# Adding the last 32 value rows of tile 2 beside the build of the second dense matrix

### Which function is being tuned?

```python
def peer_block(xt):                                      # 128 tokens
    q = (xt @ w_query).reshape(t, 8, 2, 128)             # 8 heads, two half keys
    s = einsum('thpk,pek->thpe', q, sub_keys)            # 128 scores a half
    s_a, i_a = top_k(s[:, :, 0], 16)
    s_b, i_b = top_k(s[:, :, 1], 16)
    top_s, pos = top_k((s_a[..., :, None] + s_b[..., None, :]).reshape(t, 8, 256), 16)
    idx = ...                                            # i_a * 128 + i_b at pos
    g = softmax(top_s)
    act = gelu(einsum('thkd,td->thk', u_tab[idx], xt))   # 128 u rows a token
    return einsum('thk,thkd->td', g * act, v_tab[idx])   # 128 v rows a token
```

### What was edited?

The v rows of heads 6 and 7 of tile 2 (`Z_LATE` = 96 and up) are added in steps (24, 2) to (25, 1), two a step, and are gathered one step ahead (the first three some steps earlier). Their diagonals lie in two buffers over the sub-keys of layer 0's place in `keys`, the gates of tile 2 over `bmod`. The build starts two steps earlier, and VectorE makes the second one-hot factor of every second group, not of every fourth. The top-k of an item always comes two items ahead, but for item 25, which does those of 26 and 27; before, items 14 and 18 did two.

```diff
 ITEM = {th: n for n, th in enumerate(ORDER)}
-PICKS = {n: [n + 2] for n in list(range(14)) + list(range(26, NITEM - 2))}
-PICKS.update({14: [16, 17], 15: [18], 16: [19], 17: [20], 18: [21, 22], 19: [23], 20: [24], 21: [25], 22: [26], 23: [27]})
+PICKS = {n: [n + 2] for n in list(range(24)) + list(range(26, NITEM - 2))}
+PICKS[25] = [26, 27]
 N4 = 28
 ...
 V_AT = {}
-for _i in range(PH):
+for _i in range(PH - 2):
     for _m in range(TOPK):
 ...
         V_AT[_at // TOPK, _at % TOPK] = _i * TOPK + _m
+Z_LATE = (PH - 2) * TOPK
+LATE_AT, FETCH_AT = {}, {at: [z] for at, z in V_AT.items()}
+for _j in range(2 * TOPK):
+    _at = N1 * TOPK + 2 + _j // 2
+    LATE_AT.setdefault((_at // TOPK, _at % TOPK), []).append(Z_LATE + _j)
+    _at = _at - 1 if _j >= 3 else N1 * TOPK - 8 + _j
+    FETCH_AT.setdefault((_at // TOPK, _at % TOPK), []).append(Z_LATE + _j)
 NGRP = P // 4
 ...
 for _g in range(NGRP):
-    _at = N1 * TOPK + 4 + _g // 2
+    _at = N1 * TOPK + 2 + _g // 2
     W1_AT.setdefault((_at // TOPK, _at % TOPK), []).append(_g)
-B1_ACT = [sum(i % 4 != 3 for i in range(g + 1)) for g in range(NGRP)]
+B1_ACT = [sum(i % 2 == 0 for i in range(g + 1)) for g in range(NGRP)]
 ...
         bmod = sb("bmod", [P, DEPTH, MODB])
+        gates2 = bmod[:, :, :].rearrange("p a n -> p (a n)")[:, 0:4 * TOPK]
+        diag_late = keys[:, 0, :, :]
 ...
         def gg_pre(n):
-            return gg_mem[n >= N1][:, (n % 4) * TOPK:(n % 4 + 1) * TOPK]
+            return (gg_mem[1] if n >= N1 else gates2)[:, (n % 4) * TOPK:(n % 4 + 1) * TOPK]
+
+        def diag_of(z):
+            return diag[:, z % 4, :] if z < Z_LATE else diag_late[:, z % 2, :]
 ...
                             u_row_of(n, k)
-                        if (n, k) in V_AT:
-                            v_row_of(2, V_AT[n, k])
+                        for z in FETCH_AT.get((n, k), []):
+                            v_row_of(2, z)
                         if n > N1 and k >= 4:
 ...
                     for half in range(2):
-                        ins = pe.matmul(ps[:, half, :], diag[:, z % 4, :], v_row[c][:, half * BIG:(half + 1) * BIG],
+                        ins = pe.matmul(ps[:, half, :], diag_of(z), v_row[c][:, half * BIG:(half + 1) * BIG],
                                         start=(z == 0), stop=(z == HK - 1), skip_group_check=True)
 ...
                     for k in range(TOPK):
-                        if n == N1 and k == 4:
+                        if n == N1 and k == 0:
                             pe.wait_ge(gd_w, 2 * L + 2)
 ...
                             spread_1(g)
+                        for z in LATE_AT.get((n, k), []):
+                            add_row(z)
 ...
                     act.wait_ge(w_ok, 2 * PH * L + z // TOPK + 1)
-                    if z >= 4:
+                    if z >= Z_LATE + 2:
+                        act.wait_ge(v_pe, HK * L + z - 1)
+                    elif z >= 4:
                         act.wait_ge(v_pe, HK * L + z - 3)
                     gate = gg_pre(ITEM[2, z // TOPK])[:, z % TOPK:z % TOPK + 1]
-                    act.activation(diag[:, z % 4, :], ident[:], ACT.Copy, scale=gate).then_inc(dg_in, 1)
+                    act.activation(diag_of(z), ident[:], ACT.Copy, scale=gate).then_inc(dg_in, 1)
 ...
                         for g in W1_AT.get((n, k), []):
-                            if g % 4 != 3:
+                            if g % 2 == 0:
                                 one_hots_1(g)
 ...
                                 keep_1(g)
+                        for z in LATE_AT.get((n, k), []):
+                            make_diag(z)
                     if n == 28:
 ...
                     score = [sc_mem[t][:, (2 * h + a) * P:(2 * h + a + 1) * P] for a in range(2)]
-                    m = misc[n >= N4]
+                    m = misc[n >= N1 + 2]
                     wk = m[:, 0:256].rearrange("p (a n) -> p a n", a=2)
 ...
-                    m = misc[n >= N4]
+                    m = misc[n >= N1 + 2]
                     wk = m[:, 0:256].rearrange("p (a n) -> p a n", a=2)
 ...
                         dve.wait_ge(w1_ps, NGRP * L + g - 2)
-                    if g % 4 == 3:
+                    if g % 2:
                         dve.tensor_tensor(ab1[g % 3][:, 1], iota128[:, :].unsqueeze(1).to_broadcast([P, 4, P]),
 ...
                             softmaxes(1)
-                        if (n, k) == (N1, 1):
+                        if (n, k) == (N1, 0):
                             gates(1)
```

More of the change, by code:

```diff
@@ L1514, in other_choose @@
                     t, h = ORDER[n]
-                    onehot = misc[n >= N4]
+                    onehot = misc[n >= N1 + 2]
                     dve.tensor_scalar(poshl[:, :, 0], pos[:], 4, None, ALU.logical_shift_right)
```

### What does the profiler show before the change?

How to read it: one execution, slowest core, us unless ns; L and a number is a source line. 1 busy time by engine, 2 the same in 40 slices (tenths; PEclk the granted TensorE clock), 3 DMA queues, 4 the chain that set the end, 5 groups by cost and what they waited for, 6 DMA issues and landing times.

```text
span 3510.7 us, 27047 instructions
## 1 busy us (share of the span) xinstructions
PE 2599.2 (74%) x7540; PEld 1311.2 (37%) x7540; DVE 2477.0 (71%) x5325; ACT 881.3 (25%) x2089; POOL 1857.3 (53%) x1659
## 2 busy tenths in 40 slices
PE   8999988465564556799998495765654466899993
PEld 3546773222222223544443342322222234444441
DVE  3563447878888877766666528778898887666757
ACT  2003341011125565600000211111156566200000
POOL 0001213778777786344544106777777773445454
PEclk9999999888878878799999797888877797899996
DMA  8662015999999998599999427999999995899997
GB/s 304 239 246 90 1 58 184 332 328 338 335 321 335 350 333 310 202 392 370 404 404 393 141 101 246 343 340 348 345 339 338 335 363 183 335 385 393 399 400 295
DMA packets 295942, 1044.13 MB, mean 297 GB/s; under 512 B 30336, under 2 KB 30720, under 8 KB 295424
## 3 DMA queue, kind: packets, MB, share of 16 engines
q0 software_dynamic: 231744, 847.35, 66.2%
q1 hardware_dynamic: 64064, 195.21, 14.5%
HBM read 1040.34 MB, written 2.10 MB: 297 GB/s over the span
## 4 chain that ended last, share of the span: by engine, by line
DMA 28%; PE 25%; POOL 24%; DVE 11%; issue 10%; ACT 2%; SPq 0%; DVEq 0%; ACTq 0%; POOLq 0%
POOL r L604 16%; DMA r<-peer_v,idx 15%; POOL modb L604 8%; DMA r<-peer_u,idx 7%; PE ps L963 4%; DMA modb<-peer_v,idx 3%; PE ps L814 3%; DVE r L1461 3%; PE ps L746 2%; PE ps L756 2%; DVE ps L1593 2%; PE ps L836 2%; PE ps L983 2%; DMA modb<-peer_u,idx 2%; PE ps L764 2%
## 5 line engine op out<-in xcount | busy, mean ns | idle before, releaser
L604 POOL DMA_INDIRECT r<-peer_u,idx x768 | 863.9, 1125 | 646.4 <-DVE r L1461 278.1
L1461 DVE CUSTOM_DVE_ANT_0 r<-r 128x1024 f32<-128x1024 f32 x768 | 928.1, 1224 | 324.6 <-DMA r<-peer_u,idx 320.2
L963 PE MATMUL ps<-r 128*128 128x512 f32 x680 | 412.5, 739 | 333.1 <-DMA r<-peer_v,idx 307.0
L604 POOL DMA_INDIRECT r<-peer_v,idx x354 | 416.5, 1176 | 307.5 <-DVE ps L1593 223.8
L1035 PE MATMUL ps<-r 128*128 128x512 f32 x1152 | 505.4, 594 | 8.5 <-DMA r<-peer_v 8.5
L1035 PE MATMUL ps<-modb,r 128*128 128x512 f32 x896 | 402.1, 601 | 9.4 <-DMA modb<-peer_v 9.1
L604 POOL DMA_INDIRECT modb<-peer_u,idx x256 | 318.0, 1242 | 135.8 <-issue 72.8
L1461 DVE CUSTOM_DVE_ANT_0 modb<-modb,r 128x1024 f32<-128x1024 f32 x256 | 308.6, 1225 | 77.4 <-DMA modb<-peer_u,idx 75.1
L963 PE MATMUL ps<-modb,r 128*128 128x512 f32 x344 | 204.4, 725 | 214.3 <-DMA modb<-peer_v,idx 196.9
L963 PEld LDWEIGHTS ps<-r 128*128 128x128 f32 x680 | 135.3, 220 | 547.6 <-issue 469.4
L1035 PEld LDWEIGHTS ps<-r 128*128 128x128 f32 x1152 | 219.1, 191 | 285.8 <-issue 272.7
(11 more groups left out here) (196 smaller groups left out, 3403.0 us busy)
## 6 DMA issues: line engine op xcount, KB each, us to landing
r<-peer_v SPq DMA_DIRECT2D x144, 512.0 KB, 6.8
modb<-peer_v SPq DMA_DIRECT2D x112, 512.0 KB, 6.8
r<-w_mod POOLq DMA_DIRECT2D x20, 2048.0 KB, 8.6
r<-w_query SPq DMA_DIRECT2D x8, 2048.0 KB, 12.1
r<-w_qkv SPq DMA_DIRECT2D x6, 2048.0 KB, 11.4
r<-peer_u,idx POOLq DMA_INDIRECT x768, 6.2
r<-w_mod SPq DMA_DIRECT2D x4, 2048.0 KB, 16.1
r<-bias_in SPq DMA_DIRECT2D x3, 2048.0 KB, 11.5
```

Of the source, the lines that this page charges most:

```text
L604: pool.indirect_dma_start(out=dst, out_offset=None, in_=table, in_offset=bass.IndirectOffsetOnAxis(ap=idx[:, t, col:col + 1], axis=0)).the ...
L963: ins = pe.matmul(ps[:, half, :], diag[:, z % 4, :], v_row[c][:, half * BIG:(half + 1) * BIG], start=(z == 0), stop=(z == HK - 1), skip_gr ...
L1461: dve.tensor_tensor_reduce(u_row[c], u_row[c], hx[t], 1.0, 0.0, ALU.mult, ALU.add, out).then_inc(u_free, 1)
```

### How fast was the old version?

| | before |
|---|---|
| median of 3 runs | 3514.78 us (3499.25 to 3526.96) |
| the profiled execution's own time | 3512.52 us |
| its span in the profile | 3510.7 us |
| granted TensorE clock, mean | 0.884 |
| PE, DVE, ACT, POOL busy | 74%, 71%, 25%, 53% |
| all DMA over the span | 1044.13 MB, 297 GB/s |
| v row additions on PE, L963 (r) | 680 records, 412.5 us busy |
| DMA share, 1340 to 1360 us and 1420 to 1440 us (build) | 0.99 and 0.37 |
| chain that ended last | DMA 28%, PE 25%, POOL 24%, DVE 11%, issue 10% |

### Did it help?

Change in run time: +7.2%.

The changed kernel took 3760.99 us (median of 4 runs, 3755.36 to 3769.58) beside 3520.87 us for the kernel before (4 runs): a ratio of 1.0724, with a 95% interval of 1.0688 to 1.076. The profiled execution took 3761.26 us, with a span of 3759.4 us, 248.7 us more than before.

The account below looks back on a forecast made before the run. Transfers bound items 20 to 23, and a serial chain would bound the build: 29 us saved against 127 us lost per layer, net about +100, +200 in two layers, giving 3715 us, range 3640 to 3780.

Parts of the forecast that it names:

- Items 20 to 23 are bound by transfers: Items 20 to 23: without 32 value gathers, about 62 transfer-bound steps fall to VectorE's 1.8 us, saving 29 us per layer.
- The build turns serial: Second dense matrix's build: next u gather stands behind a value gather awaiting TensorE's row addition; +127 us per layer.
- One turn is 13.5 us: Build: one value-gather issue to the next, 13.5 us; about 15 turns and a quick first step, 205 us for 78.
- The row addition: TensorE's part of one build turn: 4 x 0.61 = 2.4 us, at the mean of the whole run.
- The other parts that move are small: Diagonals, the earlier start and the top-k of items 26 and 27: small beside the +127 us of the build.
- Net +200 us: Whole kernel: saving and serial build together, about +100 us per layer, +200 us in two layers.
- The other side: Build, u row ahead of the chain: 6.5 us a step, 104 us per build, kernel about 3510 us; no separate chance given.

### Why the kernel became slower, and what the prediction had right

**The main cause.** In the build of the second dense matrix 15 steps in each of two layers went from 4.4 to 15.0 us, and items 24 and 25, which hold the build, took 317 us more in the two layers. GpSimd issues three gathers a step in order: two value rows and the next u row. The second value gather waits until TensorE has added the row three before it, and the u gather behind it waits too, though its own slot is free. VectorE needs that u row before the next one-hots, and TensorE needs those before the next addition. One turn of this circle took 14.1 to 15.9 us in the trace, 15.0 in the mean. In each turn's wait TensorE's granted clock fell to 0.50, so that nearly all spreads in the circle ran at the lower level. With only the u gather issued one step earlier the step fell to 7.4 us and the kernel from 3761 to 3539 us, with two steps earlier to 5.6 us and 3484 us; all engines had the same work in the three kernels.

The Trainium skill, page "DMA: Bandwidth & Descriptors", section "Anatomy of one DMA", states that DMA engines do not wait on semaphores: a wait happens on the issuing sequencer, before dispatch. By that rule a gather that must wait holds up whatever is behind it on its engine; the trace agrees, with GpSimd idle 10.7 to 14.3 us ahead of each of the 15 such value gathers of layer 0 and the u gather issued 1.24 us after it.

**Point by point.** The forecast was 3715 us, in a range of 3640 to 3780; 3761 us was measured, beside 3521 us for the kernel before. (The experiments ran beside runs of the kernel before with a median of 3505 us.)

- *Items 20 to 23 are bound by transfers and would fall to VectorE's 1.8 us a step, 29 us saved a layer.* Right in kind: 64 steps took 116 us, 1.81 us each, and VectorE was busy for 93 of 100 us. The saving was 23.5 us a layer. 64 steps had taken 139.5 us before, a mean of 2.18 us a step and not the 2.27 us of the stretch that was read.
- *The build turns serial, through the u gather that stands behind a waiting value gather.* Right, shown by the runs with that gather ahead.
- *One turn is 13.5 us, and about 15 turns and a quick step are 205 us in place of 78: +127 us a layer.* The count was right: 15 turns, and one quick step of 5.4 us, the last and not the first. The turn is the term that was mis-sized: it took 15.0 us, so that the 16 steps took 229 us, and they had taken 73 us before, not 78. Items 24 and 25 as a whole lost 158.7 us a layer. In the turn, the u row took 5.2 us to land, not 4.2, which had been read from a build in which it was alone on the queue; 0.30 us between two gathers and 0.26 us ahead of the first had been left out. The row addition was priced too high, 2.4 us for 1.7 to 1.9 in two turns of three (2.7 to 3.0 in the third), which hid part of the miss. The path was a little different too: TensorE began after the first four one-hots and did both groups' spreads in one stretch, 1.04 + 3.78 us, where the forecast had 3.0 us for all the one-hots and 1.7 us for the last group's spread. That these sums nearly agree is in part luck, as the spreads ran at a clock of 0.50 or little above and the forecast had priced them at a mean of 0.70.
- *The other parts that move are small.* Right: with the moved rows put back alone, the kernel took 3489 us where the kernel before took 3505 us, 0.5% less. A step was 0.4 us shorter there, with fewer one-hots on ScalarE, and the stretch after the build 4 us shorter a layer.
- *Net +200 us.* It was +240 us. The smaller saving and the dearer build add up to more than the difference. In the traces 8 us a layer came back after the build, which was not foreseen; about 4 of them are there with the moved rows put back too, and no run isolates the rest.
- *The other side: were the u rows ahead of the chain, a step would be TensorE's, 6.5 us, and the time about 3510 us.* With the u rows two steps ahead the step was 5.6 us and the time 3484 us. The estimate had priced the spreads at a granted clock of 0.70 and an addition at 2.4 us; at the 1.00 that TensorE got there, two additions and two groups of spreads took 5.4 us.

**What the idea is worth without its fault.** With the u gathers two steps ahead the kernel took 3484 us; with the rows not moved at all, but the rest of the change kept, 3489 us. The ratios to the kernel before are 0.995 and 0.9953, with intervals that overlap. The 24 us a layer that items 20 to 23 save (115.6 against 139.6) are given back in items 24 and 25 (162.1 against 135.1 us). There TensorE is the limit: with the 32 additions kept but their gathers left out, it was busy for 98% of the build at the full clock and a step was still 5.4 us, for 4.2 us with the additions back in their old places.

### What carries over to other kernels?

Before work is moved into a stage because its transfers are idle, write down for each engine's in-order list what stands behind every new wait, and follow one full turn back to the wait; if the circle closes within one step, its latency is the step (15.0 us here, with TensorE's own work 5.4). A gather that may wait belongs behind those whose slots are free: issuing the next u rows ahead of it cost nothing and was worth 277 us here. Then compare the moved work with what is busy in the new place: a stage with idle DMA engines may have no idle TensorE to give.

### What did the runs show of the hardware?

- TensorE's granted clock differed widely between stretches. In items 20 to 23 of layer 0 it was 0.87 with TensorE busy for 60.5 of 100 us (kernel before, 1280 to 1380 us), and 0.50, the lower level of 1.2 GHz, for all of 1240 to 1340 us in the changed kernel, where TensorE was busy for 23.3 of 100 us:

```profile
1240.00:1340.00 100.00, 23.26 (x90) 19.92 (x90) 92.95 (x239) 61.68 (x156) 75.25 (x59) 0.50 0.89 308
```

  In the build it was 0.69 before and 0.72 in the changed kernel with its long waits (1360 to 1560 us), and 1.00, the level of 2.4 GHz, with the late rows added but not gathered. The busy share alone does not order these: with the rows put back it was 0.97 with TensorE busy for 26.2 of 50 us, while the kernel before had 0.69 with 33.7 of 50 us, its records being longer at the lower clock. A spread record lasted 377 to 378 ns before, 413 to 430 ns in the changed kernel, 280 to 296 ns with the rows put back, and 275 ns with the late gathers left out. So the build with the added rows had quicker spreads than the one before, but so had the build without them: it was not the added work that they needed. What sets the clock no run here isolates.
- A u gather of 512 KB landed in 4.2 us when it was alone on the queue in the build, in 5.2 us when it stood between two value gathers, 1.24 us from each, and in 6.2 us in the transfer-bound items. The Trainium skill, page "DMA: Bandwidth & Descriptors", section "Anatomy of one DMA", fits a transfer from GpSimd as 2.0 us and its bytes over 436 GB/s, an estimate of 3.2 us for 512 KB; the measured 4.2 us is longer, and decides.
- A gather held GpSimd for 0.94 us in the changed build, where the DMA share was 0.32, and for up to 1.97 us in the one with the u rows two steps ahead, where it was 0.82. In both, gathers were issued 0.30 us after one another. What sets the time no run here isolates.
